# Attention step of a hybrid decoder: a one-column exponential on ScalarE at the head of the step; on VectorE query roping behind both normalisations, with the values' sum of squares between them

## The edit

At the head of each step that has a block of exponentials, ACT takes the exponential of one column of a constant into a spare tile. On DVE the order in a step was: maxima, query rope, normalise i = 0, normalise i = 1, key rope, copy of the transposed probabilities, sum of squares of this step's gv. It becomes: maxima, normalise i = 0, sum of squares of the gv of the step before, normalise i = 1, query rope, key rope, copy of the transposed probabilities. A last sum of squares stands behind the loop.

```diff
--- before.py
+++ after.py
@@ -728,6 +728,7 @@
         st = [mem("st%d" % i, [128, 7, 4]) for i in range(3)]
         qb = [mem("qb%d" % i, [128, 512], BF16) for i in range(2)]
         qT = mem("qT", [128, 4, 128], BF16)
+        spare = mem("spare", [128, 1])
         kf, ks_, vf, vs_ = [mem("st_" + c, [128, 128]) for c in ("kf", "ks", "vf", "vs")]
         assert offs[0] <= ACTA, offs[0]
         actA = place("actA_%d" % l, ACTA, [128, 8, WX], BF16)
@@ -991,6 +992,10 @@
             around[0] = 8
 
 
+        def act_exp_table():
+
+            act.activation(out=spare[:, :], in_=eps[:, 0:1], func=AF.Exp)
+
         def act_exp(p, n):
             if qs[n] == "small":
                 q = at_bank["s", p, n, 0]
@@ -1103,6 +1108,8 @@
                 if t >= 1:
                     act_kT(0, t - 1)
             for t in range(steps):
+                if inside(t - 3):
+                    act_exp_table()
                 if inside(t - 2):
                     act_qT(*pn(t - 2))
                 if inside(t - 3):
@@ -1237,23 +1244,22 @@
                 dve.tensor_tensor(out=s[:, 2, :], in0=s[:, 1, :], in1=tab("sk", o, o + 4), op=ALU.add).then_inc(
                     *up("sink", key))
 
-        def dve_pnorm(p, n):
-            for i in (1,) if qs[n] == "small" else range(2):
-                small = qs[n] == "small"
-                s = st[2] if small else st[i]
-                key = (l, p, n, i)
-                R, w = (64, 1) if small else (128, 4)
-                dve.wait_ge(*at("exp", key))
-                dve.wait_ge(*at("e_sink", key))
-                dve.tensor_tensor(out=s[0:R, 5, 0:w], in0=s[0:R, 3, 0:w], in1=s[0:R, 4, 0:w], op=ALU.add).then_inc(
-                    *up("den", key))
-                dve.wait_ge(*at("den", key))
-                dve.reciprocal(out=s[0:R, 6, 0:w], in_=s[0:R, 5, 0:w]).then_inc(*up("rden", key))
-                dve.wait_ge(*at("rden", key))
-                for hh in range(w):
-                    part = Ps[:, :] if small else P[i][:, hh, :]
-                    ins = dve.tensor_scalar(out=part, in0=part, scalar1=s[0:R, 6, hh:hh + 1], scalar2=None, op0=ALU.mult)
-                ins.then_inc(*up("p_norm", key))
+        def dve_pnorm(p, n, i):
+            small = qs[n] == "small"
+            s = st[2] if small else st[i]
+            key = (l, p, n, i)
+            R, w = (64, 1) if small else (128, 4)
+            dve.wait_ge(*at("exp", key))
+            dve.wait_ge(*at("e_sink", key))
+            dve.tensor_tensor(out=s[0:R, 5, 0:w], in0=s[0:R, 3, 0:w], in1=s[0:R, 4, 0:w], op=ALU.add).then_inc(
+                *up("den", key))
+            dve.wait_ge(*at("den", key))
+            dve.reciprocal(out=s[0:R, 6, 0:w], in_=s[0:R, 5, 0:w]).then_inc(*up("rden", key))
+            dve.wait_ge(*at("rden", key))
+            for hh in range(w):
+                part = Ps[:, :] if small else P[i][:, hh, :]
+                ins = dve.tensor_scalar(out=part, in0=part, scalar1=s[0:R, 6, hh:hh + 1], scalar2=None, op0=ALU.mult)
+            ins.then_inc(*up("p_norm", key))
 
         def dve_pT(p, n):
             if qs[n] == "small":
@@ -1292,10 +1298,14 @@
             for t in range(steps):
                 if inside(t - 3):
                     dve_max(*pn(t - 3))
+                    if qs[pn(t - 3)[1]] != "small":
+                        dve_pnorm(*pn(t - 3), 0)
+                if gv_at(t - 1):
+                    dve_gv(*gv_at(t - 1))
+                if inside(t - 3):
+                    dve_pnorm(*pn(t - 3), 1)
                 if inside(t - 1):
                     dve_q(*pn(t - 1))
-                if inside(t - 3):
-                    dve_pnorm(*pn(t - 3))
                 if kv_at(t) is not None:
                     dve_k(1, kv_at(t))
                 if inside(t - 2) and pn(t - 2)[1] == nq - 1:
@@ -1304,8 +1314,8 @@
                     dve_pT(*pn(t - 3))
                 if ada_at(t):
                     dve_ada(0, ada_at(t))
-                if gv_at(t):
-                    dve_gv(*gv_at(t))
+            if gv_at(steps - 1):
+                dve_gv(*gv_at(steps - 1))
 
 
         def pool_caches(p):
```

## What the kernel has to compute

```python
h = rms_norm(x, g1) * (1 + sc1) + sh1
z = h @ w_in
q, k, v, gu, gv = jnp.split(z, ...)
q = rope(q...); k = rope(k...)
# sink_attention:
s = einsum('bnqkgd,bnjkd->bnkgqj', q, k) * HEAD_DIM ** -0.5
s = where(mask, s, NEG)
m = maximum(s.max(axis=-1), sk)
p = exp(s - m[..., None])
p = p / (p.sum(axis=-1) + exp(sk - m))[..., None]
o = einsum('bnkgqj,bnjkd->bnqkgd', p, v)
# gating MLP:
u = gelu(gu)
gvn = rms_norm(gelu(gv), gm_gain)
gm = u * (W_s @ gvn + b)
x = x + gt1 * (concatenate([o, gm]) @ w_out)
# then the channel sub-layer: conv_ffn(...), x = x + gt2 * f
```

## Baseline

| | before |
|---|---|
| median of 3 runs | 3203.7 us (3199.43 to 3206.67) |
| the profiled execution | 3199.99 us, span 3198.9 us |
| PE busy | 2960.4 us, 93% |
| DVE busy | 1773.9 us, 55% |
| ACT busy | 906.8 us, 28% |
| chain that ended last | PE 83%, DMA 9%, DVE 3%, ACT 3%, issue 2% |
| ACT table loads in the group of the attention's exponential (L1015) | 34, 1283 ns each |
| ACT table loads in the group of gv's GELU (L1095) | 40, 1283 ns each |

### One profiled run, no edit

The page is one execution under the profiler, slowest core; times in us unless marked ns, Lnnn a source line. Parts: engine busy times, 40 slices in busy tenths (PEclk is TensorE's granted clock), DMA queues, the critical chain, the costliest instruction groups (busy, mean ns, idle before and its releaser), DMA issues.

```text
span 3198.9 us, 59704 instructions; the slowest of 8 cores (3191.1 to 3198.9 us)
## 1 busy us (share of the span) xinstructions
PE 2960.4 (93%) x22076; PEld 1845.7 (58%) x22076; DVE 1773.9 (55%) x4436; ACT 906.8 (28%) x1921; POOL 148.8 (5%) x285
## 2 busy tenths in 40 slices
PE   2299889999999999999999798999999999999996
PEld 1155446656666666666665444566666666666664
DVE  0657753474555555555545687546555555555546
ACT  3247751151111111111113477504211111111124
POOL 0000000000000000000000000000000000000000
PEclk8599989999999999999999999999999999999998
DMA  9965469666866676667675911474784433344424
GB/s 227 167 110 82 84 108 228 115 106 114 141 108 104 113 117 114 106 105 133 106 120 90 162 29 18 91 175 75 128 145 80 80 71 69 74 80 80 80 55 106
DMA packets 59931, 343.46 MB, mean 107 GB/s; under 512 B 5592, under 2 KB 20216, under 8 KB 23808
## 3 DMA queue, kind: packets, MB, share of 16 engines
q0 software_dynamic: 40208, 286.64, 52.2%
q1 hardware_dynamic: 19440, 52.99, 6.4%
HBM read 607.30 MB, written 21.01 MB: 196 GB/s over the span
## 4 chain that ended last, share of the span: by engine, by line
PE 83%; DMA 9%; DVE 3%; ACT 3%; issue 2%; DVEq 0%; ACTq 0%; POOL 0%; POOLq 0%; SPq 0%
PE P L1676 21%; PE P L1688 20%; PE P L1639 17%; PE P L1387 7%; DMA ring<-w_all 6%; PE P L678 3%; PE P L941 3%; PE P L1660 3%; PE P L808 3%; PE P L776 2%; PE P L318 2%; DMA x_keep<-xT 1%; ACT Pr L1015 1%; PE P L382 1%; DVE P L1232 1%
## 5 line engine op out<-in xcount | busy, mean ns | idle before, releaser
L1355 DVE SCALAR_TENSOR_TENSOR xT<-P,modT,xT 128x386 f32<-128x386 f32 (+5 forms) x1152 | 682.3, 595 | 545.1 <-PE P L1639 377.2
L1676 PE MATMUL P<-hT,ring 128*128 128x388 bf16 (+2 forms) x3120 | 514.2, 320 | 0.0
L1688 PE MATMUL P<-hT,ring 128*128 128x386 bf16 (+2 forms) x3120 | 509.4, 318 | 0.0
L1734 ACT ACTIVATE c<-P,table_s 128x386 f32<-128x386 f32 (+3 forms) x264 | 172.2, 654 | 1172.6 <-PE P L1676 1172.6
L1688 PEld LDWEIGHTS P<-hT,ring 128*128 128x128 bf16 x3120 | 304.2, 97 | 177.8
L1676 PEld LDWEIGHTS P<-hT,ring 128*128 128x128 bf16 x3120 | 303.7, 98 | 177.1 <-issue 1.2
L1639 PE MATMUL P<-gT,ring 128*128 128x386 bf16 (+2 forms) x2208 | 389.3, 319 | 0.0
L1783 DVE TENSOR_TENSOR gT<-c,P 128x386 bf16<-128x386 f32 (+2 forms) x264 | 140.9, 534 | 371.3 <-PE P L1688 337.5
L1639 PEld LDWEIGHTS P<-gT,ring 128*128 128x128 bf16 x2208 | 214.8, 97 | 129.6
L1639 PE MATMUL P<-gT,far 128*128 128x343 bf16 (+2 forms) x1248 | 216.0, 315 | 0.0
L292 POOL DMA_DIRECT2D ring<-w_all x202 | 106.6, 529 | 2311.3 <-PE P L1688 1215.4
(11 more groups left out here) (194 smaller groups left out, 3157.3 us busy)
## 6 DMA issues: line engine op xcount, KB each, us to landing
ring<-w_all POOLq DMA_DIRECT2D x202, 1024.0 KB, 12.6
far<-w_all POOLq DMA_DIRECT2D x60, 1024.0 KB, 12.7
away<-w_all POOLq DMA_DIRECT2D x10, 1024.0 KB, 14.0
xT<-x SPq DMA_DIRECT2D x4, 2320.0 KB, 46.3
xT<-x SPq DMA_DIRECT2D x2, 4060.0 KB, 25.1
y<-xT SPq DMA_DIRECT2D x8, 686.0 KB, 5.9
xT<-x_keep SPq DMA_DIRECT2D x1, 3605.0 KB, 18.2
xT<-x_keep SPq DMA_DIRECT2D x1, 3090.0 KB, 40.7
```

The lines of the kernel that those rows point to most:

```text
L1355: ins = dve.scalar_tensor_tensor(out=xT[:, m, xc(a):xc(a) + p], in0=bank[b][:, 0:p], scalar=modT[:, l, gate + m, 0:1], in1=xT[:, m, xc(a): ...
L1676: ins = pe.matmul(bank[b][:, 0:z - a + 2], v[:, k, :], hT[:, k, hc(a) - 2:hc(z)], start=(k == 0), stop=(k == NCH - 1))
L1688: ins = pe.matmul(bank[b][:, 0:z - a], v[:, 16 + k, :], hT[:, k, hc(a):hc(z)], start=(k == 0), stop=(k == NCH - 1))
L1734: act.activation(out=ring_c(fc, ti)[:, 0:p], in_=bank[b][:, 0:p], func=AF.Identity, bias=tab("cb", l * 44 + fc, l * 44 + fc + 1), scale=ta ...
```

## A guess before measuring

The prediction took DVE to bound late steps after the change, TensorE and its tail the early ones. About 8 us gained late less 1.5 us lost early gave 6.5 us off: 3197 us, range 3190 to 3204.

## On the chip

Run time stayed within half a per cent, down by 0.39%.

The kernel took 3190.2 us (median) against 3201.1 us for the kernel before on the same chip: the ratio is 0.9961, 95% interval 0.9948 to 0.9975. The medians are 11 us apart; the ratio stands for 12.5 us. Two of the six timed runs of the kernel after took 3702 and 3736 us, with the four cores of one die at a mean TensorE clock near 0.8, and are not in the ratio. The profiled execution took 3189.55 us.

A forecast was written before the change was run, and what follows sets the result against it.

The forecast's parts named there:

- The 2.0 us out of the chain up to the normalisation: Late steps: table load pulled into ACT's 1.52 us wait, 0.69 us sum of squares off the maxima's path; 2.0 us out.
- The gain of the late step, 0.6 us: Late steps: about 0.6 us left after hand-overs in each of about 13 steps of the two layers, 8 us.
- the 1.4 us that DVE idled: Late step: DVE idled only 0.36 and 1.03 us, so at most 1.4 of the 2.0 us can be had.
- that DVE would bound the step afterwards: Late steps: query rope now stands between second normalisation and transposed copy, so DVE becomes what bounds the step.
- several hand-overs: Late steps: hand-overs between DVE, PE and ACT, GELU's table load still behind the gating product, leave about 0.6 us.
- The early steps, 1.5 us lost: Early steps: query rope uses up DVE's idle time before the key rope; 0.1 us lost in each of some 16.
- the 1.26 us that DVE idled ahead of the key rope: Early steps: DVE's idle time before the key rope, 1.26 us, claimed to be used up by the query rope.
- The sum: Whole kernel: 8 us gained in late steps, 1.5 us lost in early ones, net about 6.5 us off.

## Afterwards

### Why the prediction got the side right, and where it was wrong

In this part a late step is one without a key and value projection, an early step one with it, and the closing step the last of a layer, which has no full query projection left. Steps are measured from one of DVE's copies of the transposed probabilities to the next where nothing else is said.

**The main cause.** In a late step the kernel before was bound by DVE: some 10.2 us of its own work and 1.03 us in which it waited for TensorE to transpose the probabilities it had just normalised, together the 11.25 us of the step. The change puts the query rope into that wait, and the hidden table load and the early sum of squares make the exponentials all but ready when DVE, without the rope, comes to them (0.48 us of wait is left in the step of 1956 to 1966 us). Then the loop of TensorE and ACT bounds the step, at 10.81 us. In layer 0's late steps with an adaLN product, where both have a little more to do, the two limits are 11.56 and 11.15 us. The parts pay only together. With DVE's new order alone the kernel took 1.0020 times the time before (1.0002 to 1.0037): DVE waited 1.21 us for the exponentials instead. With the head exponential alone it took 0.9996 times (0.9974 to 1.0018), the wait of 1.03 us unchanged. With both, but the rope in its old place, the step was 11.27 us and the kernel no faster than before. All of the change together gave 0.9961 (0.9948 to 0.9975).

**The 2.0 us out of the chain up to the normalisation: not a gain by itself.** The prediction read the late step as maxima, table load, exponentials, normalisation and transposes, because the chain of waits runs there, and took 2.0 us out of it. With the load alone hidden the step stayed at 11.26 us: DVE was busy with the rope while the exponentials came, and a chain that passes through ACT does not show that. The prediction itself said that the rope ran for nothing under the exponentials; that is why earlier exponentials bring nothing as long as it does.

**The gain of the late step, 0.6 us: right in size, and in part by luck.** It was 0.61 us in six steps of layer 0 and 0.72 us in five of layer 1 (0.54 and 0.59 from one of ACT's copies to the next). The 0.6 us was a share of the 1.4 us that DVE idled in one step of layer 0 (1.03 us of it in every late step, 0.36 us in that one alone), with no sum behind it; the limit that set the gain was another.

**Its reason, that DVE would bound the step afterwards: wrong.** DVE's idle time in the step was the right place to look for the ceiling, but the step came to rest above it. The new limit is TensorE's two projections, 6.9 us, then ACT's load of the GELU's table, 1.28 us, the GELU, two copies and the query transposes. With that load moved ahead of the projection's end the late step fell from 10.86 to 10.16 us (at ACT's copy) and the kernel to 0.9934 times the time before; only then did the query transposes wait for DVE. The prediction named this load as one of several hand-overs and took no limit from it. The limit could be read before the change: where a stretch at 1.2 GHz had put TensorE and ACT behind DVE, the kernel before ran the next step at 10.81 us, and only then came back to 11.26. On core 1 ACT's copies stood 12.56, 10.81, 11.14 and 11.26 us apart; the first three of them:

```profile
1952.88 1.03 ACT L1044 ACTIVATE PT<-P 128x1024 bf16<-128x1024 bf16 x1
...
1965.44 1.03 ACT L1044 ACTIVATE PT<-P 128x1024 bf16<-128x1024 bf16 x1
...
1976.25 1.03 ACT L1044 ACTIVATE PT<-P 128x1024 bf16<-128x1024 bf16 x1
```

**The early steps, 1.5 us lost: wrong, nothing was lost.** They stayed at 12.95 and 12.60 us. The prediction let the rope use up the 1.26 us that DVE idled ahead of the key rope. But the rope stood ahead of the key rope before as well, only further ahead; what is new ahead of it is the sum of squares. 0.98 us of that idle time was still there in layer 0 and 0.65 in layer 1, and the key rope started no later in the step. The loss came only where the exponentials were late: with DVE's new order alone the early steps of layer 1 took 12.76 us.

**The sum: too small.** The prediction added up 6.5 us; the two attentions gained 12.2 us on the mean core (12.5 at ACT's copies), and the timed medians are 11 us apart. Of the 5.7 us between, 1.5 are the loss in the early steps that did not come. 2.0 are the step behind the closing one in each layer, 0.9 and 1.1 us shorter, which the prediction put at nothing. 0.7 are the thirteen late and closing steps, 8.7 us where 8 was forecast. The last 1.5 fell between the early and the late steps and elsewhere, and were not followed. From one of ACT's copies to the next the closing step seems to be the outlier, down from 11.03 and 11.26 us to 9.15; at DVE's it fell by 0.8 and 0.6 us like the others. With load and sum of squares moved and the rope back in its old place, ACT's closing step was still 10.06 and 10.16 us, so those two are not the whole of its fall.

**The clock, which the prediction did not look at.** Before, TensorE was granted 1.2 GHz for 28.6 us a core within the attentions, after for 14.5 us. In late steps this cost little. At ACT's copies, late steps of layer 1 that such a stretch touches, or follows within 9 us, took 11.70 us before, the others 11.31, which would make 1.6 of 6.2 us the clock's. But at DVE's copies eight of the ten late steps of layer 1 that hold such a stretch took no longer than the same step on cores at full clock (11.26 or 11.63 us): DVE bound the step, and TensorE caught up in the next. One such stretch on core 1, in the kernel before: TensorE's rows, then the granted clock, the column behind POOL's.

```profile
1951.75 0.61 PE L889 MATMUL P<-tableb_s,Pr 128*128 128x128 bf16 x8 [1.28 <-DVE Pr L1255]
1953.08 0.61 PE L889 MATMUL P<-tableb_s,Pr 128*128 128x128 bf16 x8 [0.73 <-DVE Pr L1255]
...
1954.88 4.33 PE L808 MATMUL P<-ring,hT 128*128 128x512 bf16 x14
```

```profile
1950.40:1953.80 3.40, 1.40 (x22) 1.10 (x22) 2.11 (x11) 3.37 (x7) 0.00 (x0) 1.00 0.00 0
1953.80:1957.20 3.40, 3.40 (x18) 1.50 (x15) 3.18 (x13) 0.93 (x3) 0.00 (x0) 0.50 0.00 0
```

TensorE waited 1.28 and 0.73 us for DVE's normalisation, and the query projection behind it ran slowly. Three steps on, with waits of 0.63 and 0.73 us, the clock stayed at its upper level. The Trainium skill, "TensorE: Matmul & The Clock Gate", section "A second HAM failure mode: psum-queue depth-cycling", tells of a kernel in which frequent short idle times between groups of matmuls made the clock swing. This trace agrees in so far as no wait ahead of the fall was longer than 1.28 us; no run here changed these waits alone.

**What stays open.** The early sum of squares was not taken out by itself, so its share is not measured. The 1.6 us gained between the two attentions were not followed. The mean core gained 14.1 us and the slowest of the profiled execution 10.4; why the cores end further apart was not tried.

### What to carry to other kernels

Before hiding a load or moving an operation, write down for each engine its own work and its waits in one step: an engine whose waits and work add up to the step is the limit, even where the chain runs through another. Work that is free under one wait may be worth more in a different wait of the same engine, and such a move may pay only when what it then needs comes earlier too; a test of one part alone would have dropped both. Count the steps at the end of a pipeline by themselves; here the last two of each layer gave 3.5 of 12.2 us. And measure a step at the engine that bounds it: at another engine's events, a shift between the two looks like a gain or a loss of that step.

### What the runs showed of the hardware

- A one-column exponential costs ACT 0.20 us and takes the 1.28 us table load with it. A load ahead of an operation that waits starts only when the wait is over (1.68 us of idle time ahead of the GELU's load), so the load adds to the chain; one ahead of a column that waits for nothing does not. The Trainium skill, "ScalarE: Activation LUTs", section "What ACT_TABLE_LOAD costs", gives about 1283 ns for the load, as here, and 1380 ns more for a drain at a switch. No row here shows the drain: with DVE's new order alone the exponentials started at 1956.53, right behind the load that began at 1955.24; with the GELU's table loaded early the load began at 1957.36, right behind the last operation of the exponentials, which ended at 1957.34.
- The lower clock came less often where the late steps were shortest. Of 40 late core-steps in layer 1, so many were at 1.2 GHz for a part of the step or of the 9 us ahead: 14 in the kernel before, 2 with the change, 6 with DVE's new order alone, 15 with the head exponential alone, 12 with the rope put back, 0 with the GELU's table loaded early as well. With DVE's new order alone the late steps were as long as before (11.44 against 11.45 us at ACT's copies), so the length of the step does not settle it.
- A fall of the clock costs little where another engine bounds the step. In the kernel before, TensorE of core 1 was at 1.2 GHz for 3.40 us in a step that took 12.56 us at ACT's copies; the two behind it took 10.81 and 11.14 us in place of 11.26, and DVE's copies around the fall (1953.86 and 1965.12) stood 11.26 us apart.
